# Weight chunks stored in DRAM as two contiguous halves, each chunk still read by one DMA

**Profile.** One profiled execution on the slowest core, in us unless ns is written; L12 is line 12 of the kernel. 1 busy time (PEld: TensorE's weight loads), 2 busy tenths in 40 slices (PEclk: granted clock), 3 DMA queues, 4 the chain that ended last, 5 costly groups with the idle time before them and its releaser, 6 DMA issues.

```text
span 575.7 us, 9397 instructions; the slowest of 8 cores (571.7 to 575.7 us)
## 1 busy us (share of the span) xinstructions
PE 550.9 (96%) x2962; PEld 373.6 (65%) x2962; DVE 467.9 (81%) x563; ACT 379.0 (66%) x464; POOL 118.3 (21%) x116
## 2 busy tenths in 40 slices
PE   6899999996998799999999999999999999999997
PEld 5888899993555466666666666666666666655752
DVE  0044548899988788999999999999999999987896
ACT  0145640313795779787788878778887878787791
POOL 0300036685000304201111101111110113331110
PEclk8999999998899799999999999999999999999997
DMA  7999999999999999999999999999999999999971
GB/s 204 323 300 326 338 332 334 339 339 324 323 339 343 335 324 345 341 340 343 343 310 343 336 340 342 344 326 342 338 340 334 340 342 335 334 345 335 327 214 43
DMA packets 28862, 184.88 MB, mean 321 GB/s; under 512 B 3235, under 2 KB 4329, under 8 KB 7496
## 3 DMA queue, kind: packets, MB, share of 16 engines
q1 hardware_dynamic: 28094, 183.24, 95.5%
q10 hardware_dynamic: 720, 1.04, 0.5%
HBM read 182.65 MB, written 1.62 MB: 320 GB/s over the span
## 4 chain that ended last, share of the span: by engine, by line
PE 72%; DMA 9%; SPq 6%; DVE 6%; issue 5%; ACT 1%; POOL 0%; DVEq 0%; ACTq 0%; POOLq 0%
PE psum L444 18%; PE psum L445 18%; PE psum L448 18%; PE psum L432 12%; DMA sb_ring<-w_down 6%; SPq L406 4%; DMA sb_ring<-w 3%; DVE sb_work L873 2%; DVE sb_w_lo L360 2%; PE psum L490 1%; PE psum L508 1%; PE psum L595 1%; PE psum L499 1%; PE psum L625 1%; PE psum L473 1%
## 5 line engine op out<-in xcount | busy, mean ns | idle before, releaser
L360 DVE TENSOR_TENSOR sb_w_lo<-sb_ring,sb_w_hi 128x2048 fp32r<-128x2048 f32 (+2 forms) x151 | 335.9, 2239 | 27.5 <-PE psum L448 16.6
L354 ACT ACTIVATE sb_w_hi<-sb_ring 128x2048 fp32r<-128x2048 f32 (+2 forms) x151 | 274.6, 1835 | 58.5 <-PE psum L448 41.9
L444 PE MATMUL psum<-sb_w_hi,sb_mix_hi 128*70 128x512 f32 (+1 forms) x412 | 162.3, 395 | 1.5 <-DVE sb_mix_lo L903 0.9
L445 PE MATMUL psum<-sb_w_hi,sb_mix_lo 128*70 128x512 f32 (+1 forms) x412 | 161.0, 392 | 0.0
L448 PE MATMUL psum<-sb_w_lo,sb_mix_hi 128*70 128x512 f32 (+1 forms) x412 | 111.5, 394 | 4.1 <-DVE sb_w_lo L360 4.0
L432 PE MATMUL psum<-sb_ring 128*128 128x100 f32 (+2 forms) x832 | 101.9, 283 | 5.2 <-DMA sb_ring<-w 5.2
L432 PEld LDWEIGHTS psum<-sb_ring 128*128 128x128 f32 x832 | 98.5, 193 | 11.2 <-issue 11.1
L448 PEld LDWEIGHTS psum<-sb_w_lo,sb_mix_hi 128*70 128x70 f32 x412 | 57.4, 141 | 43.0 <-issue 8.5
L444 PEld LDWEIGHTS psum<-sb_w_hi,sb_mix_hi 128*70 128x70 f32 x412 | 58.2, 141 | 39.7 <-issue 4.7
L445 PEld LDWEIGHTS psum<-sb_w_hi,sb_mix_lo 128*70 128x70 f32 x412 | 58.1, 141 | 36.0 <-issue 1.1
L1065 POOL COPY sb_work<-sb_f_hist 128x8 f32<-128x8 f32 (+1 forms) x22 | 43.0, 1957 | 126.8 <-DVE sb_work L946 69.9
(11 more groups left out here) (116 smaller groups left out, 313.8 us busy)
## 6 DMA issues: line engine op xcount, KB each, us to landing
sb_ring<-w_up SPq DMA_DIRECT2D x86, 1024.0 KB, 20.4
sb_ring<-w_down SPq DMA_DIRECT2D x39, 1024.0 KB, 23.3
sb_ring<-w SPq DMA_DIRECT2D x25, 1024.0 KB, 28.9
sb_ring<-w_out SPq DMA_DIRECT2D x16, 1024.0 KB, 14.6
sb_ring<-w_down SPq DMA_DIRECT2D x4, 512.0 KB, 28.0
sb_ring<-w_down SPq DMA_DIRECT2D x8, 256.0 KB, 20.9
sb_ring<-x SPq DMA_DIRECT2D x4, 396.0 KB, 6.6
sb_ring<-w SPq DMA_DIRECT2D x4, 256.0 KB, 7.8
```

The source lines that it names most:

```text
L354: act.activation(w_hi[:, n % SPLITS, cols], ring[:, slot(n), cols], ACT.Copy).then_inc(hi_made, 1)
L360: dve.tensor_tensor(w_lo[:, n % LOWS, cols], ring[:, slot(n), cols], w_hi[:, n % SPLITS, cols].bitcast(F32), ALU.subtract).then_inc(lo_mad ...
L444: pe.matmul(out, hi, w, start=start, stop=False, skip_group_check=True)
L445: pe.matmul(out, lo, w, start=False, stop=False, skip_group_check=True)
```

**Old kernel.**

- time, median of 3 runs: 575.54 us (574.75 to 576.21)
- the profiled execution's own time: 577.31 us
- span of its slowest core: 575.7 us (the eight cores: 571.7 to 575.7)
- PE, DVE, ACT, POOL busy: 96%, 81%, 66%, 21% of the span
- DMA packets, bytes: 28862, 184.88 MB
- HBM read: 182.65 MB
- mean DMA rate over the span: 321 GB/s

**Task.**

```python
def trunk_layer(x, attend_fn, conv_hist, ffn_hist, w_in, b_in, conv_w, conv_b, conv_ln_g, conv_ln_b,
                w_out, b_out, ln1_g, ln1_b, ffn_w_up, ffn_conv_w, ffn_conv_b, ffn_w_down, ln2_g, ln2_b):
    proj = jnp.einsum('btd,dc->btc', x, w_in) + b_in                   # 2048 -> 3328 columns
    q, k, v, glu = jnp.split(proj, [ATTN_WIDTH, ATTN_WIDTH + KV_WIDTH, ATTN_WIDTH + 2 * KV_WIDTH], axis=-1)
    attn, new_k, new_v = attend_fn(q, k, v)                            # window 128, sinks
    a, g = jnp.split(glu, 2, axis=-1)
    c, new_conv = causal_dwconv(conv_hist, a * jax.nn.sigmoid(g), conv_w, conv_b)
    c = jax.nn.silu(layer_norm(c, conv_ln_g, conv_ln_b))
    mix = jnp.einsum('btm,md->btd', jnp.concatenate([attn, c], axis=-1), w_out) + b_out
    x = layer_norm(ALPHA * x + mix, ln1_g, ln1_b)
    h = jnp.einsum('btd,df->btf', x, ffn_w_up)                         # 2048 -> 11008
    h, new_ffn = causal_dwconv(ffn_hist, h, ffn_conv_w, ffn_conv_b)
    hu, hg = jnp.split(h, 2, axis=-1)
    f = jnp.einsum('btf,fd->btd', jax.nn.silu(hg) * hu, ffn_w_down)    # 5504 -> 2048
    return layer_norm(ALPHA * x + f, ln2_g, ln2_b), new_k, new_v, new_conv, new_ffn
```

**Change tried.** The host lays every chunk out in DRAM as `(2, 128, 1024)` in place of `(128, 2048)`: the left halves of the 128 rows first, 4096 B each, then the right halves. The DMA of a chunk reads it back through a rearranged view, so the bytes in SBUF, the ring, the semaphores and all compute instructions are the same. A DMA of a whole chunk thus has 256 runs of 4096 B where it had 128 runs of 8192 B. The pieces of the first and of the last four chunks keep their 128 runs of 2048 or 4096 B, read from inside one half.

```diff
-_INS = dict(x=(P, KT, XW), w=(N_RAW, P, CHUNK), w_out=(KT, P, CHUNK), w_up=(2 * FT, P, CHUNK), w_down=(FT, P, CHUNK),
+_INS = dict(x=(P, KT, XW), w=(N_RAW, 2, P, CHUNK // 2), w_out=(KT, 2, P, CHUNK // 2),
+            w_up=(2 * FT, 2, P, CHUNK // 2), w_down=(FT, 2, P, CHUNK // 2),
...
+        def by_halves(block_of):
+            return block_of.rearrange("h p c -> p h c")
+
+        def in_half(cols):
+
+            start = cols.start % (CHUNK // 2)
+            return slice(start, start + cols.stop - cols.start)
...
-                sp.dma_start(ring[:, 0, cols], dram["w"][0, :, cols]).then_inc(first_loaded[i], 16)
+                sp.dma_start(ring[:, 0, cols], by_halves(dram["w"][0])[:, 2 * i // X_PARTS, in_half(cols)]).then_inc(first_loaded[i], 16)
...
-                sp.dma_start(ring[:, raw_slot(c), :], dram["w"][c]).then_inc(w_loaded[raw_slot(c)], 16)
+                sp.dma_start(ring[:, raw_slot(c), :].rearrange("p (h c) -> p h c", h=2), by_halves(dram["w"][c])).then_inc(w_loaded[raw_slot(c)], 16)
...
                 slot_free(n)
+                src = by_halves(src)
+                if n not in IN_PIECES:
+                    sp.dma_start(ring[:, slot(n), :].rearrange("p (h c) -> p h c", h=2), src).then_inc(loaded(n)[0], 16)
+                    continue
                 for i, cols in enumerate(pieces(n)):
-                    sp.dma_start(ring[:, slot(n), cols], src[:, cols]).then_inc(loaded(n, i)[0], 16)
+                    sp.dma_start(ring[:, slot(n), cols], src[:, 2 * i // len(pieces(n)), in_half(cols)]).then_inc(loaded(n, i)[0], 16)
...
+    def halves(chunks):
+
+        return chunks.reshape(-1, P, 2, CHUNK // 2).transpose(0, 2, 1, 3)
+
+    shared = dict(w=halves(w), w_out=halves(out), w_up=halves(up), w_down=halves(ffn_w_down[0].reshape(FT, P, CHUNK)),
```

More of the change, by code:

```diff
@@ L1138, in layouts @@
                ident=np.eye(P, dtype=np.float32))
-    shared = dict(w=w, w_out=out, w_up=up, w_down=ffn_w_down[0].reshape(FT, P, CHUNK),
+    def halves(chunks):
+        return chunks.reshape(-1, P, 2, CHUNK // 2).transpose(0, 2, 1, 3)
+    shared = dict(w=halves(w), w_out=halves(out), w_up=halves(up), w_down=halves(ffn_w_down[0].reshape(FT, P, CHUNK)),
                   ln2_g=np.broadcast_to(ln2_g[0], (OWN, D_MODEL)), ln2_b=np.broadcast_to(ln2_b[0][:BY_DVE * BANK], (OWN, BY_DVE * BANK)),
```

**Forecast.** The prediction took the weight stream to bound the kernel from end to end; a packet's fixed part added 2.7 us, SyncE's issues were hidden and compute added nothing, giving 578.2 us, between 570 and 591.

**Effect.** Run time went up by 2.1%.

| | before | after |
|---|---|---|
| time, median | 575.15 us (574.75 to 576.21, 4 runs) | 587.98 us (587.15 to 588.79, 4 runs) |
| ratio, 95% interval | | 1.0208 [1.0183, 1.0233] |
| span of the page's core | 575.7 us | 586.7 us |
| median span of each die's cores | 572.3 and 572.7 us | 584.7 and 584.2 us |

The change makes the kernel 12.8 us slower. The experiments further down ran on two chips on which, in every execution, TensorE's mean granted clock was near 0.93 or lower on at least two cores, in place of 0.98 on all of them, and on which the kernel before took 591.24 and 592.14 us, so they are read on the cores with a granted clock above 0.97.

The account below looks back on a forecast made before the run.

Parts of the forecast that it names:

- What was said of the bound: Whole kernel: the weight stream bounds it, ending near 546 us; one per cent of DMA rate is worth about 5.4 us.
- The size of the packet's fixed part: Whole weight stream: a fixed part per packet costing 0.5% at 4 KB, 2.7 us over 540 us.
- two windows of 2 and 3 us: Small packets at 6 to 8 us, 331 GB/s, and at 540 to 543 us, 305 GB/s, disagreeing on a fixed part.
- four issues in 8.11 us: SyncE's up chunks: 2.03 us each; true part doubled stays just under the transfer's 3.09 us, so hidden.
- the queue would hold fewer chunks: SyncE's queue: with twice the packets, issues wait for the queue instead of for slots; no time cost expected.
- The rival, that 4096 B runs spread better over DRAM: Weight stream: rate rises 1% to 342 GB/s, ends 5 us earlier, kernel 570 us; 0.25 for faster by over 0.3%.

**Why the prediction was wrong.**

**What was said of the bound: right.** The forecast was that the weight stream bounds the kernel from end to end, that a per cent of its rate is worth about 5.4 us, and that the tail has nothing of the change in it. The last down chunk that is read whole landed at 546.0 us before and at 556.8 us after, the tail behind it took 29.7 and 29.9 us, and the rate in the long middle fell from 339 to 330 GB/s with the DMA engines at a share of 1.00 in both. The stream itself ends later than the 546 us of the forecast: the last four chunks, in pieces of the same size before and after, and the rows of the last layer norm kept the DMA share at 0.93 to 0.98 up to 555 us before.

**The size of the packet's fixed part: the step that failed.** The prediction took a fixed part that costs 0.5% at 4096 B, 2.7 us, and the kernel took 12.8 us more. The fixed part measured 9 ns per packet on undisturbed packets (309 ns for 8192 B, 159 ns for 4096 B, 84 ns for 2048 B), which is 9 of 309 ns for each row that is now read in two packets, or 8.1 of 388.3 ns, 2.1%, in the mean with all contention in it. This is the main cause of the outcome: 21248 more packets at 9 ns on 16 engines are 12.0 us, or 10.8 us by the means, of the 12.8 us measured. Three other runs, read on the cores with a granted clock above 0.97, leave no other cause of that size: with 4096 B packets in plain rising order of address the kernel lost the same 11.5 us, and 11.2 us on a second chip; with whole 8192 B rows and the 512 KB jumps it lost nothing; with 2048 B packets it lost 35.0 us, where the packet times give 35.9.

**Why it was mis-sized.** The prediction weighed two windows of 2 and 3 us against each other, 331 and 305 GB/s, and then chose 0.5%. Windows that short carry the waits of a few hundred packets: the first of them read 331 GB/s before and 263 GB/s after with the same loads in it. The second, from 540 to 543 us, was also misread as pieces of 2 KB: its packet records are 171 of 4096 B, 24 of 8192 B and none of 2048 B. The durations of single packets in the same trace held the answer, since the kernel before already has 8192, 4096 and 2048 B packets; their medians give the 9 ns before any change.

**SyncE: right in the end, wrong in the reason.** The prediction read four issues in 8.11 us as 2.03 us each behind a full queue, and estimated that the true issue work, doubled, would come just under the 3.09 us of a transfer. Each of the four took 0.33 us, and the rest of the 8.11 us was waiting for slots of the ring. Where nothing holds it up, an issue takes 0.33 us with 128 runs and 0.37 us with 256, far under a transfer. The issues of 3.2 us after the change are mostly waiting for room in a full queue. That the queue would hold fewer chunks, and the waiting move from the slots to the issues, was right: waits for slots fell from 245.5 to 100.5 us, the landing in the chain took 23.9 us after issue and no longer 33.9 us. Neither is seen to cost time. With 512 runs per chunk the DMA share of the long middle was still 0.98 to 1.02.

**The rival, that 4096 B runs spread better over DRAM, didn't happen:** mean packet times of 8192 B were 388.3 ns without the jumps and 388.3 and 387.2 ns with them, and what a row takes above its undisturbed time stayed at 79 and 78 ns when the change split it in two packets.

**What stays open.** The packet times account for 10.8 to 12.0 us. The whole program lost 12.8 us, the slowest profiled core 11.0 us, the median core of the two dies 12.4 and 11.5 us. The remaining 0.8 to 2.0 us of the whole program weren't traced to anything. Nor was it traced why the loss of rate was uneven: 2.7% in the long middle, 1.5% from 12 to 196 us and 1.2% from 196 to 330 us. In which part of the path the 9 ns pass isn't shown either.

**What to carry to other kernels.**

Where DMA engines are busy all the time, count packets as well as bytes: each packet cost 9 ns beside its 27.3 B per ns, so of the run lengths tried here the longest was best, and 8192 B beat 4096 B by 2%. Read such a cost from the durations of single packets of several sizes in the trace of the kernel before, by their medians, not from the rate in a short window. And a chain of waits that names the DMA-issuing instruction for 38% of the span told here of a full queue, not of a slow issuer: the DMA share was 1.00, and an issue that nothing held up took 0.37 us.

**What the runs showed of the hardware.**

The fixed part was paid in full although the engines didn't run at their undisturbed rate: 16 x 8192 B / 309 ns would be 424 GB/s and the stream moved 339. The waiting goes with the bytes, 79 ns for a row of 8192 B in one packet, 78 ns in two (2 x (198.2 - 159)) and 79 ns in four (4 x (103.8 - 84)), and leaves no slack in which a packet's fixed part could hide.

The price of the smaller packets depends on TensorE's clock. Core 6 of the run with 8192 B packets and jumps (us; PE, PEld, DVE, ACT, POOL busy; PEclk, DMA share, GB/s):

```profile
150.00:200.00 50.00, 43.90 (x201) 27.83 (x200) 41.96 (x45) 37.41 (x48) 3.00 (x5) 0.93 1.00 341
200.00:230.00 30.00, 30.00 (x123) 18.42 (x122) 24.09 (x21) 23.10 (x23) 4.85 (x6) 0.83 0.97 319
230.00:400.00 170.00, 170.00 (x702) 104.79 (x701) 144.65 (x162) 125.41 (x131) 26.06 (x30) 0.85 0.99 326
```

Core 0 of the same execution:

```profile
230.00:400.00 170.00, 170.00 (x775) 104.16 (x774) 159.91 (x179) 137.96 (x142) 27.72 (x32) 1.00 1.00 340
```

TensorE, busy for 43.90 of the first 50 us, is busy throughout from 200 us on, at a mean granted clock of 0.83 and 0.85, between its level of 2.4 GHz (1.00) and that of 1.2 GHz (0.5), and the stream moves 326 GB/s where core 0 moves 340. The DMA share is 0.99 on the one and 1.00 on the other, so the share alone doesn't tell which engine sets the pace. On the cores with the lower clock the kernel before took 588.7 us, and 4096 B packets in order 588.8 us: TensorE ends later there than the slower stream lets the other cores end (584.3 us), and the 12 us vanish. With 2048 B packets the clock no longer matters, 607.7 us at a clock near 0.93 and 607.8 us above 0.97. So a chip with the lower clock would have called packets of 4096 B free.

Before a DMA change is timed, look at how the chain of waits ends. The chain of the kernel before gives TensorE 72% of the span at a clock of 0.976 on that core, but it ends, ahead of the tail, in SyncE's issues and a DMA landing of 33.92 us (DMA 9%, SPq 6%). On the core with a clock of 0.933 and 4096 B packets in order it had TensorE 87%, DMA 2% and SPq 1%, and there the rate of the stream didn't show.
